# Earlier filter-weight, decay and memory-token loads, and paired weight pieces with rows of 16 KB, in an eight-core encoder block

### Which function is being tuned?

```python
p = rms_norm(x, g_mix) @ w_in                    # 2048 x (2048 GLU + 3*1024 Hyena)
y_conf  = silu(layer_norm(depthwise_conv31(glu(p_conf))))
k2      = hyena_filters(...)                     # sin-MLP @ w_filt, times an exponential decay, normalised
y_hyena = x2 * conv(x1 * conv(v, k2[0]), k2[1])  # two-sided FFT convolutions over all 256 tokens
x += concat(y_conf, y_hyena) @ w_out
x += cross_attention(rms_norm(x), rms_norm(mem), w_q, w_k, w_v, w_o)   # 4 heads, 256 memory tokens
x += (silu(depthwise_conv3(gate)) * val) @ w_ffn_down                   # gate, val = rms_norm(x) @ w_ffn_up
return rms_norm(x, g_final)
```

### What was edited?

GpSimd issues the next filter's `w_filt` load and the second decay half ahead of its sum for the present filter. The CONFORMER slot leaves the ring altogether, which leaves 16 slots; the DECAY slot takes no piece behind number 42. The memory tokens stand ahead of piece 58 (the third `w_q` piece); their first half waits for the last piece in DECAY, their second for `conf_done` and `x2_done`, semaphores of the mixing stage. From `w_k` on (pieces 72 to 247), two pieces go in one 2 MB transfer from a tensor in which a partition's two pieces are contiguous (16 KB), into seven pairs of neighbouring slots, 14 in all; slot 14 is used again for the last four pieces, which come singly.

```diff
@@ -82,13 +82,19 @@
-SLOTS_AT = tuple(5 + 8 * n for n in range(10)) + (85, 93, 101, 109, 117, 149, 157)
+SLOTS_AT = tuple(5 + 8 * n for n in range(10)) + (85, 93, 101, 109, 117, 149)
 FIRST_SLOTS = 10
-TOKENS0, TOKENS1, SPECTRUM0, SPECTRUM1, SPECTRUM2, DECAY, CONFORMER = range(FIRST_SLOTS, len(SLOTS_AT))
+TOKENS0, TOKENS1, SPECTRUM0, SPECTRUM1, SPECTRUM2, DECAY = range(FIRST_SLOTS, len(SLOTS_AT))
 JOIN_AT = {TOKENS0: PIECE_AT["proj3", 1], TOKENS1: PIECE_AT["proj3", 3], SPECTRUM0: PIECE_AT["proj2", 1],
-           SPECTRUM1: PIECE_AT["proj2", 3], SPECTRUM2: PIECE_AT["proj3", 2], DECAY: PIECE_AT["proj1", 3],
-           CONFORMER: PIECE_AT["proj3", 1]}
-MEM_AT = Q0 + 6
+           SPECTRUM1: PIECE_AT["proj2", 3], SPECTRUM2: PIECE_AT["proj3", 2], DECAY: PIECE_AT["proj1", 3]}
+LAST_PIECE_THERE = OUT0 + 2
+MEM_AT = OUT0 + 18
+
+
+
+PAIRS0 = K0
+PAIRS_END = PIECES - 4
+PAIRS = tuple((low, low + 1) for low in range(0, DECAY - 1, 2))
 def slot_plan():
@@ -96,11 +102,19 @@
     plan, held, uses = [], {}, {}
     free_at = {slot: JOIN_AT.get(slot, slot - FIRST_SLOTS) for slot in range(len(SLOTS_AT))}
-    for i in range(PIECES):
-        usable = [slot for slot in free_at if slot not in (DECAY, CONFORMER) or i < Q0]
+    for i in range(PAIRS0):
+        usable = [slot for slot in free_at if slot != DECAY or i <= LAST_PIECE_THERE]
         slot = min(usable, key=lambda n: (free_at[n], n))
         plan.append((slot, uses.get(slot, 0), held.get(slot)))
         uses[slot], held[slot], free_at[slot] = uses.get(slot, 0) + 1, i, i
+    for i in range(PAIRS0, PAIRS_END, 2):
+        low, high = min(PAIRS, key=lambda pair: max(held[slot] for slot in pair))
+        plan += [(low, uses[low], max(held[low], held[high]))] * 2
+        uses[low], held[low], held[high] = uses[low] + 1, i, i + 1
+    for i in range(PAIRS_END, PIECES):
+        slot = min(range(DECAY), key=held.get)
+        plan.append((slot, uses[slot], held[slot]))
+        uses[slot], held[slot] = uses[slot] + 1, i
     return plan, held
@@ -139,6 +153,7 @@
         slots = [at(f"slot{n}", kb, [P, PIECE]) for n, kb in enumerate(SLOTS_AT)]
+        pairs = {low: at(f"pair{low}", SLOTS_AT[low], [P, 2 * PIECE]) for low, _ in PAIRS}
         par = at("par", 0, [P, PARAM_COLS])
         ident = at("ident", 2.5, [P, P])
         ones = at("ones", 3, [P, P])
@@ -335,17 +350,21 @@
                 elif slot == DECAY:
                     sp.wait_ge(taps_windowed, FILTERS)
-                elif slot == CONFORMER:
+                if PAIRS0 <= i < PAIRS_END:
+                    sp.dma_start(pairs[slot][:, :], weight_pairs[(i - PAIRS0) // 2]).then_inc(landed[slot], 16)
+                else:
+                    sp.dma_start(slots[slot][:, :], weights[i if i < PAIRS0 else i - (PAIRS_END - PAIRS0)]).then_inc(landed[slot], 16)
+
+            def load_tokens(g):
+                sp.dma_start(xg_all[:, 4 * g:4 * g + 4, :], x_all_t[:, 4 * g:4 * g + 4, :]).then_inc(x_landed[g], 16)
+
+            def load_memory(t):
+                if t == 0:
+                    sp.wait_ge(piece_used, HELD[DECAY] + 1)
+                else:
                     sp.wait_ge(conf_done, 8)
                     sp.wait_ge(x2_done, 1)
-                sp.dma_start(slots[slot][:, :], weights[i]).then_inc(landed[slot], 16)
-
-            def load_tokens(g):
-                sp.dma_start(xg_all[:, 4 * g:4 * g + 4, :], x_all_t[:, 4 * g:4 * g + 4, :]).then_inc(x_landed[g], 16)
-
-            def load_memory(t):
-                sp.wait_ge(piece_used, HELD[(DECAY, CONFORMER)[t]] + 1)
                 sp.dma_start(mem_sb[:, t, :], mem_n[:, t, :]).then_inc(mem_landed[t], 16)
             sp.dma_start(xg_all[:, 0:2, :], x_all_t[:, 0:2, :]).then_inc(first_tokens_landed, 16)
@@ -363,7 +382,7 @@
             load_decay(sp, 0)
             sp.dma_start(dft_sb[:, :, :], dft).then_inc(dft_landed, 16)
             sp.dma_start(par[:, 0:COL["g_mix"]], params[:, 0:COL["g_mix"]]).then_inc(params_landed, 16)
-            for i in range(4, PIECES):
+            for i in [*range(4, PAIRS0), *range(PAIRS0, PAIRS_END, 2), *range(PAIRS_END, PIECES)]:
                 if i == MEM_AT:
                     load_memory(0)
                     load_memory(1)
@@ -427,11 +446,11 @@
             pool.dma_start(ident[:, :], ident_c).then_inc(consts_landed, 16)
             pool.dma_start(fold[:, :], fold_c).then_inc(consts_landed, 16)
             for f in range(FILTERS):
-                sum_filter(f)
                 if f + 1 < FILTERS:
                     load_w_filt(pool, f + 1)
                 if f == 1:
                     load_decay(pool, 1)
+                sum_filter(f)
                 if f + 1 < FILTERS:
                     load_skip(f + 1)
                 if f == 0:
@@ -459,6 +478,9 @@
                 slot, uses, _ = PLAN[i]
                 pe.wait_ge(landed[slot], 16 * (uses + 1))
+                if PAIRS0 <= i < PAIRS_END:
+                    k = (i - PAIRS0) % 2
+                    return pairs[slot][:, k * PIECE:(k + 1) * PIECE]
                 return slots[slot]
             def wide(i, stationary, banks, start, stop, residual=False):
@@ -1584,7 +1606,8 @@
             stream[i] = down[4 * n + more[0]]
         else:
             stream[i] = by_kind[kind][n]
-    return stream
+    pairs = stream[PAIRS0:PAIRS_END].reshape(-1, 2, P, PIECE).transpose(0, 2, 1, 3).reshape(-1, P, 2 * PIECE)
+    return np.concatenate([stream[:PAIRS0], stream[PAIRS_END:]]), np.ascontiguousarray(pairs)
 def kernel(x, mem, g_mix, w_in, conf_dw_w, conf_dw_b, conf_ln_g, conf_ln_b, hyena_short_w,
```

More of the change, by code:

```diff
@@ L126, in view, with block_program @@
     return bass.AP(ap.tensor, ap.offset, [ap.ap[0], *dims])
-def block_program(nc, weights, x_all_t, x_win_t, x_own, mem_n, params, g_final, features, w1, w_inner, w_filt, skip,
+def block_program(nc, weights, weight_pairs, x_all_t, x_win_t, x_own, mem_n, params, g_final, features, w1, w_inner, w_filt, skip,
                   decay, dft, idft, idft_own, ident_c, fold_c, out):
@@ L337, in load_piece @@
                     sp.wait_ge(taps_windowed, FILTERS)
-                elif slot == CONFORMER:
-                    sp.wait_ge(conf_done, 8)
-                    sp.wait_ge(x2_done, 1)
-                sp.dma_start(slots[slot][:, :], weights[i]).then_inc(landed[slot], 16)
+                if PAIRS0 <= i < PAIRS_END:
+                    sp.dma_start(pairs[slot][:, :], weight_pairs[(i - PAIRS0) // 2]).then_inc(landed[slot], 16)
+                else:
+                    sp.dma_start(slots[slot][:, :], weights[i if i < PAIRS0 else i - (PAIRS_END - PAIRS0)]).then_inc(landed[slot], 16)
             def load_tokens(g):
@@ L347, in load_memory @@
             def load_memory(t):
-                sp.wait_ge(piece_used, HELD[(DECAY, CONFORMER)[t]] + 1)
+                if t == 0:
+                    sp.wait_ge(piece_used, HELD[DECAY] + 1)
+                else:
+                    sp.wait_ge(conf_done, 8)
+                    sp.wait_ge(x2_done, 1)
                 sp.dma_start(mem_sb[:, t, :], mem_n[:, t, :]).then_inc(mem_landed[t], 16)
@@ L1624 @@
     p = np.arange(P)
+    weights, weight_pairs = weight_stream(*(first(w) for w in (w_in, w_out, w_q, w_k, w_v, w_o, w_ffn_up, w_ffn_down)))
     common = {
-        "weights": weight_stream(*(first(w) for w in (w_in, w_out, w_q, w_k, w_v, w_o, w_ffn_up, w_ffn_down))),
+        "weights": weights, "weight_pairs": weight_pairs,
         "mem_n": np.ascontiguousarray(mem.reshape(2, P, D).transpose(1, 0, 2)),
@@ L1664 @@
         })
-    order = ("weights", "x_all_t", "x_win_t", "x_own", "mem_n", "params", "g_final", "features", "w1", "w_inner", "w_filt", "skip",
+    order = ("weights", "weight_pairs", "x_all_t", "x_win_t", "x_own", "mem_n", "params", "g_final", "features", "w1", "w_inner", "w_filt", "skip",
              "decay", "dft", "idft", "idft_own", "ident_c", "fold_c")
```

### What did one profiled run look like?

One profiled execution on the slowest core, in us unless ns is written; L12 is line 12 of the kernel. 1 busy time (PEld: TensorE's weight loads), 2 busy tenths in 40 slices (PEclk: granted clock), 3 DMA queues, 4 the chain that ended last, 5 costly groups with the idle time before them and its releaser, 6 DMA issues.

```text
span 902.3 us, 6895 instructions; the slowest of 8 cores (895.0 to 902.3 us)
## 1 busy us (share of the span) xinstructions
PE 705.7 (78%) x2948; PEld 302.1 (33%) x2948; DVE 216.4 (24%) x271; ACT 96.8 (11%) x149; POOL 55.9 (6%) x52
## 2 busy tenths in 40 slices
PE   4999889999999997889977666666766666666665
PEld 3764445575752332446322111111211111111111
DVE  3865557783425110210001000000000000000001
ACT  2221121002210510101001010000000000000010
POOL 2323220220200000001000000000000000000000
PEclk9999987888888999989999999999999999999999
DMA  8999986648486899999999999999999999999994
GB/s 251 297 346 297 355 280 207 232 141 292 160 276 228 268 332 342 346 330 327 345 347 330 344 341 348 327 341 347 344 325 338 349 335 335 345 344 333 337 347 181
DMA packets 40438, 277.16 MB, mean 307 GB/s; under 512 B 5047, under 2 KB 5080, under 8 KB 7768
## 3 DMA queue, kind: packets, MB, share of 16 engines
q1 hardware_dynamic: 38496, 271.35, 88.8%
q0 software_dynamic: 1440, 5.24, 2.2%
q10 hardware_dynamic: 472, 0.13, 0.1%
HBM read 276.44 MB, written 0.26 MB: 307 GB/s over the span
## 4 chain that ended last, share of the span: by engine, by line
DMA 59%; PE 33%; DVE 4%; ACT 1%; issue 1%; POOL 1%; ACTq 0%; DVEq 0%; SPq 0%
DMA slot<-weights 55%; PE ps L521 12%; PE ps L481 6%; PE ps L470 4%; PE ps L565 3%; PE ps L865 2%; DMA decay_sb<-decay 2%; PE ps L825 2%; DMA w_filt_sb<-w_filt 1%; DMA w_sb<-w 1%; PE ps L596 1%; PE ps L630 1%; PE ps L553 1%; POOL taps L417 1%; PE ps L644 0%
## 5 line engine op out<-in xcount | busy, mean ns | idle before, releaser
L481 PE MATMUL ps<-slot,xf_t 128*64 128x512 f32 x704 | 173.5, 614 | 92.6 <-DMA slot<-weights 92.3
L521 PE MATMUL ps<-xg_all,slot 128*128 128x256 f32 x512 | 128.6, 416 | 0.6 <-DVE xg_all L1197 0.4
L470 PE MATMUL ps<-slot,h_ff 128*64 128x512 f32 x352 | 85.2, 604 | 48.1 <-DMA slot<-weights 46.9
L481 PEld LDWEIGHTS ps<-slot,xf_t 128*64 128x64 f32 x704 | 44.3, 138 | 214.3 <-DMA slot<-weights 141.4
L521 PEld LDWEIGHTS ps<-xg_all,slot 128*128 128x128 f32 x512 | 106.9, 210 | 25.1 <-issue 8.2
L470 PEld LDWEIGHTS ps<-slot,h_ff 128*64 128x64 f32 x352 | 22.3, 136 | 110.2 <-DMA slot<-weights 66.1
L1499 DVE TENSOR_TENSOR ffn_product<-ps,par 128x384 f32<-128x384 f32 x11 | 6.1, 558 | 188.3 <-PE ps L913 188.3
L1134 ACT ACTIVATE gate_val<-ps,rstd_masked 128x512 f32<-128x512 f32 x11 | 7.6, 687 | 358.6 <-PE ps L481 358.6
L1510 DVE TENSOR_TENSOR h_ff<-ps,gate_silu 128x128 f32<-128x128 f32 x11 | 3.2, 293 | 175.6 <-ACT gate_silu L1140 175.6
L470 PE MATMUL ps<-slot,o_t 128*64 128x512 f32 x128 | 30.1, 601 | 10.9 <-DMA slot<-weights 10.8
L470 PE MATMUL ps<-slot,q_t 128*64 128x512 f32 x128 | 30.3, 601 | 9.0 <-DMA slot<-weights 8.3
(11 more groups left out here) (197 smaller groups left out, 555.7 us busy)
## 6 DMA issues: line engine op xcount, KB each, us to landing
slot<-weights SPq DMA_DIRECT2D x251, 1024.0 KB, 32.9
mem_sb<-mem_n SPq DMA_DIRECT2D x2, 1024.0 KB, 10.7
xg_all<-x_all_t SPq DMA_DIRECT2D x3, 512.0 KB, 13.7
w_filt_sb<-w_filt POOLq DMA_DIRECT2D x6, 256.0 KB, 9.8
slot<-weights SPq DMA_DIRECT2D x2, 512.0 KB, 9.2
decay_sb<-decay SPq DMA_DIRECT2D x1, 1024.0 KB, 23.6
skip_sb<-skip POOLq DMA_DIRECT2D x4, 256.0 KB, 9.5
decay_sb<-decay POOLq DMA_DIRECT2D x1, 1024.0 KB, 16.6
```

The costliest lines, as they stand in the source:

```text
L470: mm = pe.matmul(ps[rows(g), banks + b, :], stationary, w[:, c:c + HALF], start=start, stop=stop)
L481: mm = pe.matmul(ps[rows(g), bank, :], stationaries(k, g), w[:, c:c + HALF], start=start and k == 0, stop=stop and k == 1)
L521: mm = pe.matmul(ps[:, bank + t // 2, (t % 2) * S:(t % 2 + 1) * S], w[:, c:c + P], xg_all[:, 4 * q + k, :], start=(q == 0 and k == 0 and t ...
```

### What were the times without the change?

| | |
|---|---|
| time, median of 3 runs (lowest to highest) | 906.48 us (902.23 to 906.88) |
| profiled execution: time / span of its slowest core | 904.54 / 902.3 us |
| all cores, span | 895.0 to 902.3 us |
| TensorE (PE) busy | 705.7 us, 78% |
| DMA moved | 277.16 MB, mean 307 GB/s |
| chain that ended last | DMA 59%, PE 33%, DVE 4% |
| of it, waits for weight pieces (`slot<-weights`) | 55% |
| of it, `decay_sb<-decay` / `w_filt_sb<-w_filt` | 2% / 1% |

### Faster or slower?

The kernel now needs 1.5% less time.

| | before | after |
|---|---|---|
| time, median (lowest to highest) | 905.04 us of 4 runs (902.23 to 906.88) | 891.85 us of 4 runs (890.21 to 917.67) |
| ratio after to before, 95% interval | | 0.9851 (0.9811 to 0.9890) |
| the same, when timed again beside the experiments | 903.43 us of 13 | 892.42 us of 6; 0.9868 (0.9818 to 0.9917) |

The changed kernel is faster by 1.3 to 1.5%, 11 to 13 us.

The account below looks back on a forecast made before the run. From about 297 us the weight stream was taken as the bound, before that TensorE. The terms summed as 906.5 - 11.5 - 5 + 3 - 2 = 891; predicted 891.5 us, 8 times in 10 between 883 and 899.

Parts of the forecast that it names:

- step on the filters: Before 297 us, where TensorE sets the pace: earlier `w_filt` and decay loads were to save 5 us.
- the last hole ahead of it: Weight stream dry from 285 to 300 us while SyncE stands at the memory loads: 11.7 us lost.
- That closing: Early-met memory waits and the place at piece 58 were to close the hole at 285 to 300 us: 11 to 12 us.
- one slot fewer in the ring: At the start of the busy stretch, the smaller ring was to give back about one piece, 3 us.
- TensorE's wait of 4.96 us for `w_filt`: Ahead of the busy stretch, the earlier `w_filt` load was to take away this wait of 4.96 us.
- the decay half: Ahead of the busy stretch, the earlier decay load was to save some 1 to 2 us more.
- The wait is worth its own length: Before 297 us, the `w_filt` wait of 4.96 us was counted in full within the 5 us saved.
- Rows of 16 KB: In the weight stream, 16 KB rows were to change the rate little: 0.4% of 550 us, 2 us.
- Seven pairs hold enough in flight: At the tightest point, over 5 pieces are still queued; losing two to the pairs was to leave no hole.
- The strongest way to slower: In the weight stream, 2 MB transfers at 320 instead of 338 GB/s cost 31 us, about 922 us; slower had 0.05.

### Why was the prediction right, and its step on the filters wrong?

The main cause: SyncE issues all transfers in one order, and in the kernel before it stood for 22.95 us at the load of the memory tokens, which waited for a slot that TensorE freed only at 295 us. The weight stream, which sets the time from there to the end, ran dry for 11.7 us (10.7 to 12.2 us on the eight cores). The change takes the wait away. With only the place of the two loads moved six pieces back (one constant), the kernel took 0.9853 of the time before (0.9795 to 0.9911), 13.3 us less, and the whole change took 0.9851 (0.9811 to 0.9890), 905.04 to 891.85 us. What the rest of the change (pairs, filters, new waits) adds beyond that is not resolved by the timed runs. Forecast were 891.5 us.

Point by point:

- *From 297 us on the weight stream is the bound, so the last hole ahead of it counts in full.* Right. With the memory part alone the hole was gone (DMA share 0.97 and 1.01 where it had been 0.13 and 0.00) and the time fell by 9.2 us, ratio 0.9898 (0.9864 to 0.9933).
- *That closing gives 11 to 12 us, and one slot fewer in the ring gives back 3 us.* The two terms together, 8.5 us, against 9.2 us measured with the memory part alone. The price shows in the traces too: from 250 to 280 us the stream was idle for 4.8 us in the mean of the eight cores with the slot gone and the loads early, and for 1.6 us with the slot kept and the loads late, 3.2 us less. The kernel took 0.9853 instead of 0.9898 of the time before, 4 us less, but these two intervals overlap. The two kernels differ in the loads' place as well as in the slot, so this is not a measure of the slot alone.
- *TensorE's wait of 4.96 us for `w_filt`, and 1 to 2 us for the decay half, move the end by as much, as TensorE sets the pace up to 300 us: 5 us.* This step failed. The filters' part alone measured 0.9992 (0.9965 to 1.0019), 0.7 us. Whether there is a wait goes with the clock. In the profile before, all eight cores were granted 1.00 until 100 us, TensorE outran the load, and each waited 5.8 to 6.8 us for it. In the seven later profiles 46 of 56 cores were granted 0.81 from 50 to 100 us, where TensorE was busy for 50.0 of 50 us, and the load was in time (waits of 0.4 us at most) even with GpSimd's old order. In 42 of them the clock was back at 0.97 to 1.00 in the mean from 200 to 250 us, and these began the output projection at 252 to 258 us with either order. The cores that did wait were hardly later: they began it at 255 to 260 us. Only six cores had both the filters' part and 1.00 up to 100 us. With the filters' part alone two of them began the projection at 242 and 243 us, but the six other cores of that execution did not, and the time is that of the slowest core. The prediction read a wait from one execution and one clock pattern, and counted it for the slowest core of every run.
- *The wait is worth its own length.* Nor was this so. All 12 cores that waited over 4 us for `w_filt` (with the kernel before, the memory part alone, and the changed kernel without its filters' part) had TensorE idle between 110 and 120 us; their clock fell there from 1.00 and was 0.81 from 150 to 250 us. The six cores at 1.00 with the filters' part in had no such pause, kept 1.00 from 110 to 140 us, and began the projection at 229 to 243 us, where the 12 did at 255 to 260 us. That the pause brings the fall is not shown, as no run changed the pause alone on such a core.
- *What the filters' part gives inside the changed kernel* stays open. Without it the changed kernel took 0.9919 (0.9888 to 0.9951), against 0.9851 and 0.9868 with it, so 4.6 to 6.1 us; without pairs the same part gave 0.3 us (0.9895 against 0.9898). That it counts only in company with the pairs has no mechanism that the traces show.
- *Rows of 16 KB change the rate by 0.4%, 2 us.* Right in kind and somewhat small. The eight-core mean from 500 to 800 us rose from 340.1 to 341.1 GB/s with single pieces to 342.6 to 343.4 with pairs, 0.7%. For the 184.5 MB that come in pairs (the prediction had 188 MB) this is an estimated 3.6 us (184.5 MB at 340.7 and at 343.0 GB/s, the means of the two groups). In timed runs it did not stand out: pairs gave 2.4 us with the filters' part in (0.9895 to 0.9868) and lost 1.9 us without it (0.9898 to 0.9919), all within the intervals. The Trainium skill (HBM Reference, Specifications (TRN2)) gives about 358 GB/s to each core when both cores of a memory domain stream. The measured rates lie 5% and 4% below it, and which limit holds them there is not shown.
- *Seven pairs hold enough in flight.* Right where the clock was not low: on a core at 888.3 us the DMA share was 1.00 from 320 to 450 us, and on one at 883.1 us the shortest time from issue to landing of a pair was 13.8 us, more than the 6.2 us that a pair takes. On four cores granted 0.80 to 0.88 in that stretch, in the execution of 917.67 us, the share was 0.86 to 0.90; whether single pieces would have done better there is open.
- *The strongest way to slower, 2 MB transfers at 320 GB/s,* did not happen: they ran at 342 to 344 GB/s.

Forecast were 15 us in all (the terms add up to 15.5), measured 13.2 us, and 11.0 us when timed again. That the time came out within 0.4 us of the forecast is in part luck. The missing filters' term (5 us forecast, 0.7 us alone) was offset in part by the rate and the hole, which gave some 2 us more than forecast, and the kernel before itself had a median of 905.04 us beside the changed one, 1.4 us less than the 906.48 us that the forecast started from. The rest is within the spread of the runs.

### What carries over to other kernels?

Where one queue issues all transfers in order, look for the load that waits longest in it and ask what the stream has queued at that moment. Moving that load behind more of the others can give as much as removing the wait: here six pieces (an estimated 18 us of transfers at 3.1 us each) gave 13.3 us, though the tokens' first half was issued 11 us later. A wait of the pace-setting engine in one profile should be checked on other cores and executions before it is added to a sum, as its length can go with the granted clock: here it was 5.8 to 6.8 us on every core of one execution and at most 0.4 us on most cores of the others. When the slowest of eight cores is the metric, a gain that only some cores get is no gain.

### What did the hardware show that was not expected?

With two pieces landing at once, TensorE worked in longer bursts. One core with single pieces, and one of the changed kernel:

```profile
615.17 1.94 PE L482 MATMUL ps<-slot,xf_t 128*64 128x512 f32 x8 [1.31 <-DMA slot<-weights]
```

```profile
610.75 3.65 PE L503 MATMUL ps<-pair,xf_t 128*64 128x512 f32 x16
```

In stretches of 100 us between 500 and 800 us it was granted 0.86 to 0.97 (mostly 0.90 to 0.93), against 0.97 to 1.00 with single pieces, though it had the same number of matmuls to do; four cores of the execution of 917.67 us were lower still, down to 0.76. That the bursts are the cause is not shown. It cost nothing here, since TensorE waits for weights in that stretch: it was busy for 211.10 us of 300, against 197.40, and even two cores at 0.77 and 0.78 kept a DMA share of 1.00 and ended at 886.6 and 889.3 us. In a kernel nearer to TensorE's limit it could cost time; no run here tests that.

The clock of the first 300 us differed between cores that run the same program in the same execution. In one execution of the changed kernel a core with 1.00 throughout began the output projection at 228.6 us and ended at 856.0 us, while one at 0.81 between 50 and 150 us began it at 255.6 us and ended at 888.3 us, a far larger difference than the 5 to 7 us of the filters' wait. What decides it was not tried; cores of one die differed too (two at 0.81, two at 1.00 from 50 to 100 us with the filters' part alone).
